# U lows two positions earlier, a longer fill behind the first token tile, and another order of two loads

## The chip, the cores and the metric

The kernel runs on one core of one Trainium2 chip. The metric is the device time of one execution in microseconds. Five engines with instruction queues of their own take part: TensorE (PE; its weight loads are PEld), VectorE (DVE), ScalarE (ACT), GpSimd (POOL) and SyncE (SP). They meet only through semaphores.

## The reference

Two transformer blocks follow each other. The first has two layers over 256 latent and 256 context tokens. Each layer ends in a product-key expert layer (`peer`); the changed lines all lie there:

```python
s = jnp.einsum('bthcd,hckd->bthck', q, sub_keys)          # scores against 128 keys, 8 heads, 2 halves
top_s, top_i = lax.top_k(s, 16)
cand = top_s[..., 0, :, None] + top_s[..., 1, None, :]
best_s, best_j = lax.top_k(cand.reshape(B, T, 8, 256), 16)
expert = i1 * 128 + i2                                     # one of 16384 experts, 128 per token
w = softmax(best_s)
act = gelu(h . u_tab[expert])                              # per token and chosen expert
out = sum(act * w * v_tab[expert])
```

All is float32. D is 1024. In the first layer (`l == 0`) 512 tokens pass through `peer`, in the second (`l == 1`) 256. The second block (feed-forward, windowed attention with a state-space scan, feed-forward) is outside the change.

## The kernel before

**The two ways to an expert.** In layer 0 the first 128 tokens (`b.first = 128`) gather their rows: for each of 128 choices POOL issues an indirect DMA of 128 rows of `peer_u0` (`u_row`, L2100), and VectorE multiplies them with the tokens (`u_row`, L1777, one dot product of 128x1024). All other tokens are done densely: for each of 128 tiles a of 128 experts, TensorE multiplies the whole U tile with all tokens (24 matmuls of width `D` = 384 in layer 0 and 256 in layer 1, `u_product`, L755), ScalarE takes the gelu out of PSUM (L1217), and POOL stores it to `g_scratch` (L2131). This is the **U phase**. The **V phase** behind it multiplies by the routing weights and by the V tiles (L820).

**High and low.** A weight tile is split into two float32r parts. ScalarE casts it (`high`, L973); VectorE, or POOL in some stretches, subtracts the cast from the tile (`low`, on VectorE under L1403, on POOL L2121). The split tiles live in three buffers in layer 0 (`b.ahead` = 2) and four in layer 1 (`b.ahead` = 3): the high of tile a + ahead takes the buffer of tile a - 1 and waits for TensorE to be done with that.

**Positions.** The U phase of 128 tiles is cut into 640 positions, five for each tile, written as a generator `early()` on each engine. `fill(n)` advances it by n. All engines call `fill` with the same numbers, so that every engine has the same positions between the same pieces of the other work. Tile a has the positions 5a to 5a+4:
- TensorE: a quarter of the tile's matmuls (a step of six) at each of 5a to 5a+3, nothing at 5a+4.
- ScalarE: high of tile a + ahead at 5a; gelu of tile a at 5a+4.
- POOL: at 5a+2 the low of tile a + ahead, where it is POOL's; at 5a+3 the row gathers; at 5a+4 the store to `g_scratch`.
- VectorE: at 5a+2 it notes whether the low is its own; dot products of gathered rows at 5a+3; the low at 5a+4.

**The other work of the U phase.** For each token tile t of 128 tokens (4 in layer 0, 2 in layer 1): a *search* (TensorE scores `rt` L782, VectorE the top 16 with max, match_replace and max_index) with 4 fill_a + 2 fill_b positions, in which POOL does the lows (in layer 1 VectorE keeps the odd ones); then VectorE decodes the choices up to the weights WW, with 2 fill_c positions. For t = 0 of layer 0 that is all. For the others TensorE transposes the choices (`ti`, waits for WW, L532), and after another fill_c positions the *quad stage* begins: 32 quads of 4 tokens. For each quad VectorE and ScalarE make one-hots (L1403 and L1408 on VectorE, L1236 and L1241 on ScalarE), TensorE multiplies them (`ow`, four matmuls, L800), ScalarE copies the result into a stage (L1269), with fill_w positions behind each quad. VectorE's one-hots of a quad wait for TensorE's quad two before. The numbers are in `FILLS`; layer 0 has (6, 10, 14, 3), layer 1 (12, 22, 20, 2).

**Rows.** `U_TURNS[a]` names the gathered rows (of 128) that are dealt to tile a in layer 0: tiles from the end of each search to the end of its quad stage. Four buffers hold rows; row k + 4 is asked for when row k is consumed.

**The tail.** After the last quad stage POOL reads back `w_scratch` (`load_w`, 1.5 MB, L2171) and `g_scratch` (`load_g`, L2181) for the V phase.

Of the kernel before, what the change touches and what calls it, by code (L numbers as in the profile page):

```python
# [62 lines left out]
U_ROWS, V_ROWS = 4, 8  # L63


FILLS = ((6, 10, 14, 3), (12, 22, 20, 2))

ACT_TOKENS = (0, 1)
LAG = 3
# [4 lines left out]
def _u_turns():  # L74
    fill_a, fill_b, fill_c, fill_w = FILLS[0]
    search, rest = 4 * fill_a + 2 * fill_b, 3 * fill_c
    tiles, step = [], search + 2 * fill_c
    for t in range(1, 4):
        begin, step = step + search, step + search + rest + 32 * fill_w
        tiles += [a for a in range(128) if begin + (10 if t == 1 else 0) <= 5 * a + 3 < (step if t < 3 else 636)]  # L80
    turns = [[] for _ in range(128)]
    for i, a in enumerate(tiles):
        turns[a] = list(range(128 * i // len(tiles), 128 * (i + 1) // len(tiles)))
    return turns
# [64 lines left out]
def pool_skips(l, a):  # L149

    return l == 1 and a % 2 == 1
# [347 lines left out]
def tensor_program(e, M):  # L499

    pe, act, dve, pool, book = M.pe, M.act, M.dve, M.pool, M.book
    w = Waits(e)
    evacuated = [None] * 8
    kept = set()
    own = {}
# [225 lines left out]
    def peer(l):  # L731
        b = M.peers[l]
        T, HR, D = b.T, b.HR, b.D
        squares(("peer", l), 8, T, lambda k: M.ACC[:, k, 0:T])
        mods(GAP, flush=l == 1)
        ready = ("low", "h", ("peer", l), 7)
        project(("pq", l), W4, 1024, T, HR, lambda k: ("low", "h", ("peer", l), k), lambda m: (act, ("pj", ("pq", l), m)),
                n_first=2)
        if b.first:
            for i in range(2):  # L740
                w.wait_ge(dve, ("h", ("peer", l), 4 * i + 3))
                o = bank(("hx", i), (act, ("hx", i)))
                transposes(o, [M.ACC[:, 4 * i + k, 0:128] for k in range(4)]).then_inc(pe.after(("hx", i)), 1)

        def u_product(a, steps):
            name = ("u", l, a)
            w.wait_ge(dve, ready)
            w.wait_ge(*M.low(name))
            o = bank(("pu", l, a), (act, ("gelu", l, a)))
            kept.add(book.bank[("pu", l, a)])  # L750
            v = M.tile(name)
            pairs = M.three(lambda s, k: v[s][:, k, :], lambda s, k: HR[:, s, k, b.first:T], range(8))
            for n in range(steps):
                for m in range(24 * n // steps, 24 * (n + 1) // steps):
                    ins = e.matmul(o[:, 0:D], pairs[m][0], pairs[m][1], start=(m == 0), stop=(m == 23))  # L755
                if n == steps - 1:
                    ins.then_inc(pe.after(("pu", l, a), ("used", name)), 1)
                yield
            kept.discard(book.bank[("pu", l, a)])

        def early():
            for a in range(128):
                yield from u_product(a, 4)
                yield

        fill_a, fill_b, fill_c, fill_w = FILLS[l]

        filling = early()

        def fill(n):  # L770
            for _ in range(n):
                next(filling, None)

        w.wait_ge(act, ("pj", ("pq", l), 7))
        w.wait_ge(act, ("keys", l))
        quad = 0
        for t in range(T // 128):
            for h4 in range(4):
                o = bank(("rt", l, t, h4), (dve, ("top", l, t, h4)))
                for j in range(4):  # L780
                    h, c = 4 * (h4 // 2) + j, h4 % 2
                    ins = e.matmul(o[:, 128 * j:128 * j + 128], b.qT[64 * c:64 * c + 64, t, h, :],  # L782
                                   b.keys[64 * c:64 * c + 64, h, :], start=True, stop=True)
                ins.then_inc(pe.after(("rt", l, t, h4)), 1)
                fill(fill_a)
            fill(2 * fill_b)
            fill(2 * fill_c)
            if 128 * t < b.first:
                continue
            w.wait_ge(dve, ("ww", l, t))  # L790
            o = bank(("ti", l, t), (act, ("it", l, t)))
            transposes(o, (b.I1, b.I2, b.WW)).then_inc(pe.after(("ti", l, t)), 1)
            fill(fill_c)
            for _ in range(32):
                half = quad % 2
                w.wait_ge(dve, ("oh", l, quad))
                w.wait_ge(act, ("oh", l, quad))
                o = bank(("ow", l, quad), (act, ("stage", l, quad)))
                for j in range(4):
                    ins = e.matmul(o[:, 128 * j:128 * j + 128], b.OH[:, half, 0, j, :], b.OH[:, half, 1, j, :],  # L800
                                   start=True, stop=True)
                ins.then_inc(pe.after(("ow", l, quad)), 1)
                quad += 1
                fill(fill_w)
        for _ in filling:
            pass
        pe.note(("chosen", l))

        for tb in range(D // 128):
            for half in range(2):  # L810
                bank(("y", l, tb, half), (act if half == 0 else dve, ("yout", l, tb, half)), (2 * tb + half,))
        for a in range(128):
            name, x = ("v", l, a), M.AG[(a + 2) % 4]
            v = M.SR[book.buffer.get(name, 0)]
            w.wait_ge(*M.low(name))
            w.wait_ge(dve, ("alow", l, a))
            for tb in range(D // 128):
                for r, c in ((0, 0), (0, 1), (1, 0)):
                    for half in range(2):
                        ins = e.matmul(M.PS[2 * tb + half][:, :], x[:, r, 128 * tb:128 * tb + 128],  # L820
                                       v[:, c, 512 * half:512 * half + 512], start=(a == 0 and (r, c) == (0, 0)),
                                       stop=(a == 127 and (r, c) == (1, 0)), skip_group_check=True)
                if a == 127:
                    ins.then_inc(pe.after(("y", l, tb), ("used", name), ("vused", l, a)), 1)
            if a < 127:
                ins.then_inc(pe.after(("used", name), ("vused", l, a)), 1)
        for m in range(8):
            o = bank(("yt", l, m), (dve, ("xp", l, m)), (m,))
            for tb in range(D // 128):
                w.wait_ge(act if m < 4 else dve, ("yout", l, tb, m // 4))  # L830
            sums = b.Y
            if b.first:
                w.wait_ge(dve, ("vrow", 127))
                sums = [b.sum] + b.Y
            transposes(o, [y[:, 128 * m:128 * m + 128] for y in sums]).then_inc(
                pe.after(("yt", l, m)), 1)
        pe.note(("end", "peer", l))
# [111 lines left out]
def scalar_program(e, M):  # L949

    pe, act, dve, pool, book = M.pe, M.act, M.dve, M.pool, M.book
    w = Waits(e)
    A = M.A
    tiles = [0]
# [211 lines left out]
    def peer(l):  # L1166
# [78 lines left out]
        for t in range(T // 128):  # L1245
# [2 lines left out]
            e.activation(b.WW, b.WW, ACT.Exp).then_inc(act.after(("wexp", l, t)), 1)  # L1248
            fill(2 * fill_c)
            if 128 * t < b.first:  # L1250
                continue
            w.wait_ge(pe, ("ti", l, t))
            t0 = 128 * t - b.first
# [140 lines left out]
def vector_program(e, M):  # L1394
# [356 lines left out]
    def peer(l):  # L1751
# [14 lines left out]
        def u_low(a):  # L1766
            low(("u", l, a), M.u_tile(l, a), ("U", l, a // 2))
# [12 lines left out]
        def early():  # L1780
            for a in range(128):
                yield
                yield
                own = a + b.ahead < 128 and (mine[0] or pool_skips(l, a + b.ahead))
                yield
                for k in U_TURNS[a] if b.first else ():
                    u_row(k)
                yield
                if own:
                    u_low(a + b.ahead)  # L1790
                yield

        filling = early()
# [1 line left out]
        def fill(n, own=True):  # L1795
            mine[0] = own
            for _ in range(n):
                next(filling, None)
# [3 lines left out]
            u_low(a)  # L1802
        for t in range(T // 128):
            choose(l, t, fill, fill_a, fill_b, fill_c)
            t0 = 128 * t - b.first
            if t0 < 0:
                continue
            fill(fill_c)
            for quad in range(t0 // 4, t0 // 4 + 32):
                one_hot(l, quad)  # L1810
                fill(fill_w)
# [270 lines left out]
def gpsimd_program(e, M):  # L2082
# [10 lines left out]
    def peer(l):  # L2093
# [47 lines left out]
        for t in range(T // 128):  # L2141
# [3 lines left out]
            if 128 * t == b.first > 0:  # L2145
                w.wait_ge(dve, ("experts",))
                w.wait_ge(dve, ("top", l, t, 3))
                for k in range(U_ROWS):
                    u_row(k)
            fill(2 * fill_c)  # L2150
            if 128 * t < b.first:
                continue
            fill(fill_c)
            for tb in range(8):
                fill(4 * fill_w)
                n = (128 * t - b.first) // 16 + tb
# [24 lines left out]
            e.dma_start(b.GL[g % 4], M.g_scratch[2 * g:2 * g + 2, :, 0:D].rearrange("a b t -> b a t")).then_inc(  # L2181
                M.g_read[g % 4].after(("g", l, g)), 16)

        fill(5)
        w.wait_ge(pe, ("ow", l, D // 4 - 1))
        w.wait_ge(dve, ("oh", l, D // 4 - 1))
        load_g(0)
        fill(5)
        for i in range(2):
            w.wait_ge(M.w_stored[i], ("w", l, nst - 2 + i))  # L2190
        load_w(0)
        fill(3)
        load_g(1)
        load_w(1)
        fill(5)
# [151 lines left out]
```

## Time and profile before

| | us |
|---|---|
| median of 3 runs | 3488.42 (3487.06 to 3491.65) |
| the profiled execution | 3491.65 |
| its span | 3489.5 |
| U phase of layer 0 | 448 to 1131 |
| V phase of layer 0 | 1131 to 1657 |
| U phase of layer 1 | 1928 to 2401 |
| mean granted TensorE clock | 0.948 of full speed |

A page and several views were taken from one profiled execution. Busy times of engines are of that execution; the end of a matmul is modelled, so a TensorE that is busy throughout may still have small pauses. Every row names an engine, the line of the kernel, output and inputs by the program's names, and the shapes. `[1.82 <-ACT fr L973]` behind a row says that the engine was idle for 1.82 us before it, and what ended that.

### The profile page before, as it was taken

Reading aid. Unit: us, or ns where it says so; the run is one execution under the profiler, and the core shown is the slowest. Engines: PE = TensorE matmul, PEld = TensorE weight load, DVE = VectorE, ACT = ScalarE, POOL = GpSimd, SP = SyncE. Lnnn points to the kernel's source line nnn. Section 1 sums busy time; section 2 is a strip of 40 time slices with the busy share of each in tenths; the row PEclk is TensorE's granted clock in tenths of the full one; section 3 lists DMA queues with packets and bytes.
Section 4 is the critical chain, followed back from the end, with each engine's and each line's share of the span. In section 5 each row is a group of like instructions: output and inputs, shape, how many; then the busy total and the mean of one; then the engine's idle time right before and its main releaser. Section 6 shows DMA issues by size and latency. Waiting matters only on the chain.

```text
span 3489.5 us, 48111 instructions
## 1 busy us (share of the span) xinstructions
PE 3200.3 (92%) x18889; PEld 2755.1 (79%) x18889; DVE 2378.7 (68%) x4697; ACT 1527.2 (44%) x2792; POOL 776.5 (22%) x773
## 2 busy tenths in 40 slices
PE   6897999989999999999798999999999899766898
PEld 4654799989989888888657989899888798624897
DVE  2695479897887788887685878745666645476540
ACT  2334334737556333333534485854444441212430
POOL 0000046555555343441000314121111000000000
PEclk8998999999999999999999999999999999856999
DMA  6386347968789999996376666677888364301443
GB/s 215 99 258 223 103 144 245 340 229 314 256 296 359 362 365 363 365 368 251 97 231 210 204 199 218 212 275 256 289 291 289 134 196 120 113 0 61 129 146 112
DMA packets 355697, 779.47 MB, mean 223 GB/s; under 512 B 18833, under 2 KB 237969, under 8 KB 334865
## 3 DMA queue, kind: packets, MB, share of 16 engines
q1 hardware_dynamic: 274128, 470.32, 39.8%
q0 software_dynamic: 78976, 302.04, 24.1%
q10 hardware_dynamic: 2368, 4.05, 0.3%
q8 instruction: 150, 2.46, 0.3%
q14 instruction: 75, 0.61, 0.1%
HBM read 691.39 MB, written 84.93 MB: 222 GB/s over the span
## 4 chain that ended last, share of the span: by engine, by line
PE 70%; DVE 21%; ACT 7%; DMA 2%; issue 1%; POOL 0%; DVEq 0%; SPq 0%; ACTq 0%; POOLq 0%
PE ps L820 25%; PE ps L755 15%; PE ps L527 14%; PE ps L869 4%; DVE area L1411 3%; DVE fr L1403 3%; PE ps L591 3%; DVE area L1403 3%; PE ps L800 2%; PE ps L578 2%; ACT fr L973 2%; DVE acc L1403 1%; ACT area L1241 1%; PE ps L544 1%; ACT area L1236 1%; DVE area L1407 1%
## 5 line engine op out<-in xcount | busy, mean ns | idle before, releaser
L1403 DVE TENSOR_TENSOR fr<-ring,fr 128x1024 fp32r<-128x1024 f32 x623 | 775.5, 1248 | 650.0 <-ACT fr L973 646.2
L973 ACT CAST fr<-ring 128x1024 fp32r<-128x1024 f32 x678 | 707.3, 1048 | 686.1 <-PE ps L820 485.9
L755 PE MATMUL ps<-fr 128*128 128x384 f32 (+1 forms) x6144 | 964.1, 314 | 12.0 <-DVE fr L1403 12.0
L755 PEld LDWEIGHTS ps<-fr 128*128 128x128 f32 x6144 | 913.9, 192 | 18.2 <-DVE fr L1403 15.5
L820 PE MATMUL ps<-fr 128*128 128x512 f32 x3840 | 873.3, 390 | 4.4 <-DVE fr L1403 4.4
L820 PEld LDWEIGHTS ps<-fr 128*128 128x128 f32 x3840 | 722.2, 188 | 155.1 <-ACT area L1217 4.5
L527 PE MATMUL ps<-fr 128*128 128x256 f32 (+1 forms) x3312 | 482.9, 308 | 31.5 <-DVE fr L1403 31.5
L527 PEld LDWEIGHTS ps<-fr 128*128 128x128 f32 x3312 | 448.9, 194 | 64.8 <-DVE fr L1403 38.5
L2131 POOL DMA_DIRECT2D g_scratch<-area x256 | 144.7, 565 | 767.2 <-ACT area L1217 700.0
L1217 ACT ACTIVATE area<-ps 128x384 f32<-128x384 f32 (+1 forms) x256 | 113.9, 445 | 398.3 <-PE ps L755 392.0
L2121 POOL TENSOR_TENSOR fr<-ring,fr 128x1024 fp32r<-128x1024 f32 x55 | 134.6, 2447 | 455.3 <-ACT fr L973 454.9
L1403 DVE TENSOR_TENSOR area<-area 128x256 f32<-128x256 f32 (+7 forms) x365 | 196.1, 541 | 5.7 <-DMA area<-w_scratch 3.7
L2106 POOL DMA_INDIRECT plain<-in_peer_v,area x128 | 143.4, 1120 | 187.7 <-DVE area L1411 166.8
L800 PE MATMUL ps<-area 128*128 128x128 f32 x1280 | 172.5, 278 | 11.5 <-ACT area L1241 8.7
L800 PEld LDWEIGHTS ps<-area 128*128 128x128 f32 x1280 | 160.9, 191 | 21.0 <-DVE fr L1403 12.2
L1456 DVE RECIPROCAL area<-area 128x256 f32<-128x256 f32 (+1 forms) x19 | 42.9, 2258 | 188.9 <-ACT area L1002 185.0
L2181 POOL DMA_DIRECT2D area<-g_scratch x128 | 94.1, 735 | 338.5 <-DVE fr L1403 307.9
L1411 DVE SCALAR_TENSOR_TENSOR area<-plain,area 128x1024 f32<-128x1024 f32 x127 | 162.4, 1279 | 1.0
L869 PE MATMUL ps<-area,ring 128*128 128x256 f32 x704 | 157.2, 384 | 5.7 <-DMA ring<-in_w_down 4.3
L869 PEld LDWEIGHTS ps<-area,ring 128*128 128x128 f32 x704 | 135.3, 193 | 25.1 <-DMA ring<-in_w_down 4.7
L1411 DVE SCALAR_TENSOR_TENSOR area<-area,vec 128x256 f32<-128x256 f32 (+1 forms) x282 | 154.5, 610 | 0.6
L1241 ACT ACTIVATE area<-area 128x128 f32<-128x128 f32 x320 | 143.6, 512 | 0.0
(178 smaller groups left out, 3238.1 us busy)
## 6 DMA issues: line engine op xcount, KB each, us to landing
ring<-in_peer_uT SPq DMA_DIRECT2D x128, 1024.0 KB
ring<-in_peer_v SPq DMA_DIRECT2D x128, 1024.0 KB
ring<-in_w_mod SPq DMA_DIRECT2D x48, 1024.0 KB
w_scratch<-acc POOLq DMA_DIRECT2D x40, 1024.0 KB
ring<-in_w_ada SPq DMA_DIRECT2D x36, 1024.0 KB
g_scratch<-area POOLq DMA_DIRECT2D x128, 192.0 KB
area<-g_scratch POOLq DMA_DIRECT2D x64, 384.0 KB
area<-w_scratch POOLq DMA_DIRECT2D x16, 1536.0 KB, 10.1
```

What stands on the lines that cost most here:

```text
L527: ins = e.matmul(o, lhs, rhs, start=(n == 0), stop=(n == len(pairs) - 1))
L755: ins = e.matmul(o[:, 0:D], pairs[m][0], pairs[m][1], start=(m == 0), stop=(m == 23))
L800: ins = e.matmul(o[:, 128 * j:128 * j + 128], b.OH[:, half, 0, j, :], b.OH[:, half, 1, j, :], start=True, stop=True)
L820: ins = e.matmul(M.PS[2 * tb + half][:, :], x[:, r, 128 * tb:128 * tb + 128], v[:, c, 512 * half:512 * half + 512], start=(a == 0 and (r, ...
L869: ins = e.matmul(o[:, 0:256], piece[:, k, :], M.F[:, 11 * kh + k, :], start=(kh == 0 and k == 0), stop=(kh == 1 and k == 10))
L973: e.copy(hi, x).then_inc(act.after(("high", name)), 1)
L1241: e.activation(x, x, ACT.Relu, scale=b.iT[:, 3, tok:tok + 1], bias=b.iT[:, 2, tok:tok + 1]).then_inc(act.after(("oh", l, quad)), 1)
L1403: return e.tensor_tensor(o, a, b, op).then_inc(dve.after(*labels), 1)
L1411: return e.scalar_tensor_tensor(out=o, in0=a, scalar=s, in1=b, op0=op0, op1=op1).then_inc(dve.after(*labels), 1)
L2106: e.indirect_dma_start(M.v_rows[k % V_ROWS], None, A["peer_v0"], bass.IndirectOffsetOnAxis(ap=b.idx[:, k:k + 1], axis=0)).then_inc(M.v_row ...
L2121: e.tensor_tensor(v[:, 1, :], M.u_tile(l, c), v[:, 0, :].bitcast(F32), SU).then_inc(pool.after(("low", name)), 1)
L2131: e.dma_start(M.g_scratch[a, :, 0:D], b.GS[a % b.ngs]).then_inc(M.g_stored[a % b.ngs].after(("g", l, a)), 16)
```

## The change

Six edits. (1) In layer 0 fill_c is 13 in place of 14. (2) All engines advance by a third fill_c also behind token tile t = 0 of layer 0, which had two. (3) `_u_turns` counts accordingly. (4) VectorE does its low at position 5a+2, ahead of the dot products of 5a+3, in place of 5a+4; this holds in both layers. (5) and (6) In POOL's tail the waits for `w_stored` stand at the first group, load_w(0) comes right ahead of load_g(0), and the fills between are 8, 5 and 5 in place of 5, 5, 3 and 5.

```diff
-FILLS = ((6, 10, 14, 3), (12, 22, 20, 2))
+FILLS = ((6, 10, 13, 3), (12, 22, 20, 2))
...
-    tiles, step = [], search + 2 * fill_c
+    tiles, step = [], search + rest
...
             fill(2 * fill_c)
             if 128 * t < b.first:
+                fill(fill_c)
                 continue
...
                 yield
                 yield
-                own = a + b.ahead < 128 and (mine[0] or pool_skips(l, a + b.ahead))
+                if a + b.ahead < 128 and (mine[0] or pool_skips(l, a + b.ahead)):
+                    u_low(a + b.ahead)
                 yield
                 for k in U_TURNS[a] if b.first else ():
                     u_row(k)
                 yield
-                if own:
-                    u_low(a + b.ahead)
                 yield
...
             choose(l, t, fill, fill_a, fill_b, fill_c)
+            fill(fill_c)
             t0 = 128 * t - b.first
             if t0 < 0:
                 continue
-            fill(fill_c)
...
-            fill(2 * fill_c)
+            fill(3 * fill_c)
             if 128 * t < b.first:
                 continue
-            fill(fill_c)
...
-        fill(5)
+        fill(8)
+        for i in range(2):
+            w.wait_ge(M.w_stored[i], ("w", l, nst - 2 + i))
         w.wait_ge(pe, ("ow", l, D // 4 - 1))
         w.wait_ge(dve, ("oh", l, D // 4 - 1))
+        load_w(0)
         load_g(0)
         fill(5)
-        for i in range(2):
-            w.wait_ge(M.w_stored[i], ("w", l, nst - 2 + i))
-        load_w(0)
-        fill(3)
         load_g(1)
         load_w(1)
         fill(5)
```

The edit with `if 128 * t < b.first` is made in the same words on TensorE and on ScalarE.

## Rows read from the trace of the kernel before

**Rows 1.** The page: busy us, share of the span, instructions of each engine.

```profile
PE 3200.3 (92%) x18889; PEld 2755.1 (79%) x18889; DVE 2378.7 (68%) x4697; ACT 1527.2 (44%) x2792; POOL 776.5 (22%) x773
```

**Rows 2.** Stretches: length, busy (instructions) PE PEld DVE ACT POOL, clock, DMA.

```profile
597.90:708.70 110.80, 110.80 (x730) 110.42 (x728) 90.71 (x170) 86.98 (x199) 62.91 (x59) 1.00 0.96 339
...
2033.10:2104.70 71.60, 68.75 (x548) 64.76 (x549) 50.52 (x103) 71.23 (x179) 14.80 (x19) 1.00 0.67 215
```

**Rows 3.** Waits of TensorE, U phase of layer 0: total, times, longest us.

```profile
PE ps L532 <- DVE area L1403: 14.7, 3, 5.9
PE ps L755 <- DVE fr L1403: 10.3, 8, 1.8
```

**Rows 4.** Chain of work, quad stage of layer 0: start us, us, what.

```profile
1087.97 0.49 ACT area L1217
1088.46 0.58 ACT area L1236 x2
1089.04 0.77 ACT area L1241 x2
1089.81 0.47 ACT acc L1269
1090.28 0.96 ACT fr L973
...
1091.26 1.23 DVE fr L1403
1092.49 0.60 DVE area L1403
1093.09 0.52 DVE area L1408 x2
1093.61 2.29 DVE area L1777 x4
```

**Rows 5.** The same chain, TensorE: a quad after a wait, steps, a quad.

```profile
1053.70 1.16 PE ps L800 x8
1054.86 3.13 PE ps L755 x18
1057.99 0.89 PE ps L800 x8
```

**Rows 6.** VectorE in order of time, the same stage as rows 4.

```profile
1087.11 0.69 DVE L1403 TENSOR_TENSOR area<-con,area 128x512 f32<-128x512 f32 x1
...
1091.26 1.23 DVE L1403 TENSOR_TENSOR fr<-ring,fr 128x1024 fp32r<-128x1024 f32 x1 [1.82 <-ACT fr L973]
```

**Rows 7.** Chain of work, quad stage of layer 1, ScalarE: a high, a later copy.

```profile
2055.78 0.94 ACT fr L973
...
2059.94 0.47 ACT acc L1269
```

**Rows 8.** VectorE in order of time there: its low behind that high.

```profile
2056.76 1.22 DVE L1403 TENSOR_TENSOR fr<-ring,fr 128x1024 fp32r<-128x1024 f32 x1 [1.03 <-ACT fr L973]
```

**Rows 9.** Layer 0, search of t = 2, in order of time: lows of both engines.

```profile
710.28 2.39 POOL L2121 TENSOR_TENSOR fr<-ring,fr 128x1024 fp32r<-128x1024 f32 x1
710.67 3.08 DVE L1403 TENSOR_TENSOR fr<-ring,fr 128x1024 fp32r<-128x1024 f32 x1
```

**Rows 10.** The chain in the first search of layer 1, one low of VectorE.

```profile
1948.98 2.91 DVE fr L1403
```

**Rows 11.** The chain from the U phase of layer 0 into its V phase.

```profile
1115.55 12.86 DMA area<-w_scratch
...
1130.81 524.72 PE ps L820 x2304
```

**Rows 12.** Three stretches around waits of TensorE before `ti`; columns as rows 2.

```profile
779.00:790.90 11.90, 6.52 (x24) 6.20 (x23) 10.38 (x17) 0.66 (x2) 4.93 (x4) 0.57 0.89 316
...
760.00:779.00 19.00, 14.08 (x76) 13.12 (x77) 18.73 (x22) 5.41 (x8) 10.64 (x10) 1.00 0.76 249
981.00:995.70 14.70, 11.29 (x57) 11.12 (x57) 13.72 (x22) 3.51 (x6) 9.88 (x8) 0.88 0.82 293
```

More of the change, by code:

```diff
@@ L1804, in peer @@
             choose(l, t, fill, fill_a, fill_b, fill_c)
+            fill(fill_c)
             t0 = 128 * t - b.first
```

## The prediction

> **What bounds the kernel now.** I read the page first: TensorE is busy for 92% of 3489.5 us [rows 1], and the chain that ended last runs mostly through its matmuls. The changed lines touch only the two U phases (448 to 1131 us in layer 0, 1928 to 2401 us in layer 1), so I took the busy times of stretches next. In the first quad stage of layer 0 TensorE never rests, 110.80 of 110.80 us, with VectorE busy for 82% of them; the other two are like it. In the quad stages of layer 1 ScalarE is the full one, 71.23 of 71.60 us [rows 2]. Outside the quad stages TensorE waits for VectorE: 14.7 us for WW at the three transposes `ti`, 10.3 us for U lows [rows 3]. Those 25 us are about all that could be won in layer 0.
>
> **The quad stage of layer 0, position by position.** I use "a" for a U tile whose five positions begin where a quad begins (every third tile is such). Its high half is late for a reason that the chain shows: after the last matmul of tile a-1 (time 0 below) ScalarE does the gelu (0.49), its part of the next quad's one-hots (0.58 + 0.77), the copy of the quad (0.47) and only then the cast of U tile a+2 (0.96). VectorE can start that low at 3.31, and the one-hot behind it ends at 3.31 + 1.23 + 0.60 + 0.52 = 5.66 [rows 4]. TensorE moves on faster: the quad's four matmuls 0.89, three U steps 3.13 (18 matmuls), so it is at the next quad at 4.02 [rows 5]. Before, this hurts nobody: VectorE has begun that next quad's one-hots at 1087.11, does a dot product behind them, and then waits 1.82 us at the low of position 5a+4 [rows 6]; the wait is paid from idle time.
>
> **The change part by part.**
> *The low moves from position 5a+4 to 5a+2 (layer 0).* VectorE issues in program order, so whatever lies behind the low waits with it: now the one-hots of the quad at 5a+3, then the dot products of 5a+3. TensorE reaches that quad at 4.02 and its one-hots come at 5.66 plus 0.04 for the signal: a stall of 1.68. A quad that TensorE had to wait for takes 1.16 instead of 0.89 [rows 5], so 1.93 with the restart, in each period of 15 positions (3 U tiles, 5 quads; 16.98 now: 5 x 0.89 + 12 steps of 1.044).
> Following the period on: tile a ends at 7.9, the high of the next one is ready at 7.9 + 0.49 + 0.96 = 9.37, its low ends at 10.5 and its dot products (2.29 for two, 1.145 each [rows 4]) come ahead of the one-hots of the fourth quad. With one dot product these end at 12.8, with two at 13.99; TensorE is there at 12.95 (13.4 if the first tile had two). So two dot products in the middle tile cost 1.04 + 0.25 more. In the third tile two of them push back the copy ahead of the next late high by 0.9, one costs nothing. New U_TURNS deals 128 rows over 82 tiles (85 before), and in the three quad stages the first tile of a period has two rows in 13 of 19 cases, the middle one in 11 of 19, the third in 9 of 19. A period costs 1.93 + 1.04 + 0.25 = 3.22 more with two in the middle tile, otherwise 1.93, or 2.38 where the first tile has two (its one-hots for the third quad then end at 9.14, where TensorE is at 8.95, and there is a restart); 2.24 on average. The sum: 11 x 3.22 + 8 x 2.24 + 9 x 0.9 = 61 us. I take +60 us. Bounds: if only the stall at the second quad is paid, without restarts, 19 x 1.68 = 32 us; if VectorE were not held at all, 0.
> VectorE has the time for its work in either order: 5 x 1.12 for one-hots, 3 x 1.145 for lows and 4.7 x 1.145 for dot products are 14.4 us of a period. What fails is the order. The waits for gathered rows should not grow: a row is asked for when the row four before it is consumed, and the distance grows with the period.
> All of it hangs on one thing: that nothing behind a waiting low starts on VectorE. In the trace it idles for 1.82 us at the low [rows 6] with one-hots behind it whose inputs are there.
> The Trainium skill (PSUM — Partial Sum Buffer, section "Engine vs sequencer instructions") says that the queues of ScalarE, VectorE and GpSimd are strict first-in, first-out. By that rule the quad stages of layer 0 lose the 32 to 61 us worked out above; if an instruction could pass a waiting one they would lose nothing. The rule speaks against this change, and the trace agrees with it.
>
> *Layer 1 quad stages.* There ScalarE sets the pace. From the end of a high (2056.72) to its copy of the quad that will stand behind the low (2059.94) it takes 3.2 us [rows 7]; VectorE, released at 2056.76 [rows 8], ends the low and the one-hots 1.23 + 1.12 later, at 2059.11, TensorE's quad with a restart takes 1.16 [rows 5], and the copy could start at 2060.3 to 2060.45. So ScalarE is held 0.4 to 0.5 us for each tile, where before VectorE's low stood behind those one-hots. 128 positions in the two stages are 25.6 tiles: +12 us. Bounds 0 (covered by the pauses ScalarE already makes) and 15.
>
> *Search and WW in layer 0.* From the scores of a token tile to WW, VectorE is the slower one, and TensorE waits up to 5.9 us at `ti` [rows 3]. A low that comes earlier there frees TensorE earlier, but TensorE then waits longer at `ti`: the end is VectorE's. VectorE's own work up to WW changes by one low more and two rows fewer in t=1 (-1.2 us), two rows fewer in t=2 (-2.3), nothing in t=3. In t=2 a low that ran against one of POOL's (3.08 us instead of 1.23 [rows 9]) is no longer there: -1.9. Against that, fill_c 13 takes 2 + 1 + 2 steps of TensorE out of that shadow (5 x 1.04 = +5.2). The stretch between `ti` and the first quad has five rows and two or three lows ahead of the one-hots in place of 3 to 5 and three: +1.5. The third fill_c of t=0 adds 9 steps there and takes them from places later on; t=0 ends with TensorE full, so it only moves work. Sum +1.3 us, bounds -8 and +6.
>
> *Search in layer 1.* One low more ahead of WW in t=1: +1.2 us. VectorE's lows that ran against POOL's cost 2.59 to 3.28 us here, six on the chain [rows 10]; I can't tell whether two positions earlier they meet more or fewer of them. Six fewer would be -10, six more +10; I take 0.
>
> *The tail.* load_w(0) keeps its position (628) behind the g_scratch store of tile 124; it only loses load_g(0) ahead of it. It lands 12.86 us later, and V matmuls start 2.4 us after that, at 1130.81 [rows 11]. The load of w_scratch still decides; load_g(0), now 0.7 us behind it on POOL, can land last: +0.5 us, bounds -1 and +2. In layer 1 no wait stands at that place.
>
> **The sum.** 60 + 12 + 1.3 + 1.2 + 0.5 = +75 us. The profiled execution took 3491.65 us (span 3489.5, the rest lies around it), 3.2 above the median of 3488.42. So 3566 for an execution like it, 3563 against the median; I say 3562.
>
> **The rivals.**
> *The stalls are only the bare ones* (chance 0.22). If the middle and third tiles absorb their dot products because TensorE, stalled once, is late for everything else, the sum is 32 + 5 = +37: 3525 us. For it: VectorE is idle for a fifth of the stage. Against it: each later low waits for a high that is late by the same amount.
> *The clock falls on top* (chance 0.12). TensorE would rest about 3 us of each 20. In 19 us in which it waited for four U lows, 1.8 us at most [rows 3], the granted clock stayed at 1.00. In the 11.9 us with the wait at `ti` of t = 2 it was 0.57, in the 14.7 us with that of t = 3 0.88, between its two levels of 2.4 and 1.2 GHz [rows 12]. A fall of the smaller kind loses 14.7 x 0.12 = 1.8 us; one in each of 19 periods would be +34, so 3596 us. Against it: the new waits are near 2 us, and those did not bring one about.
> The Trainium skill (TensorE: Matmul & The Clock Gate, section "HAM oscillation — how this bites in real kernels") describes a kernel whose recurring waits put it back to the low clock at every turn. The trace shows that for its long waits only.
> *The low is not late in its new place, and its earliness pays* (0.10). This ends on the other side. If VectorE came to position 5a+2 with the next one-hots already done, only the gains would be left: 10.3 us of waits for lows [rows 3] and 1.9 of the collision, so 3476 us. It decides if the high were ready by 4.02 - 1.23 - 1.12 = 1.67 us after tile a-1 ends; it is ready at 3.29, and ScalarE's order is not changed.
> *The change does nothing that can be measured* (0.05): the quad stages lose 10 to 20 us, and fewer collisions and an earlier V phase give them back: 3488.
> The forecast has 0.51.
>
> **Range.** 3515 to 3592: from a little under the bare stalls to near the clock's case; the faster and the unchanged case and a part of the clock's, some 2 in 10, are left out. A measurement of this kernel can tell 0.2% (7 us) from no change. Slower by more than that: 0.51 + 0.22 + 0.12 = 0.85; within it 0.05; faster 0.10.
>
> **What would show it.** In the quad stages of layer 0: TensorE busy for some 85% instead of 100%, with 50 us or more of waits of the L800 matmuls on VectorE's one-hots, the first quad behind the late low waiting about 1.7 us, and each stage 18 to 20 us longer. VectorE should show the same idle time in front of U lows. In layer 1, ScalarE's copy waiting 0.4 us or so for TensorE at each tile and stages 5 to 6 us longer. The waits at `ti` remain at 5 to 7 us each. V phases, attention and the second block unchanged. I would be wrong if VectorE's one-hots lead TensorE by a quad behind the low, if the middle tile's dot products lie in waits already counted, or if the collisions in layer 1's search change by more than a few.

## The result

The changed kernel takes 3578.12 us (median of 4 runs, 3572.33 to 3581.07), the kernel before 3489.07 us (4 runs): ratio 1.0259, 95% interval 1.0245 to 1.0273. It is 89 us slower. Forecast were 3562 us, a range of 3515 to 3592 us, and "slower" with 0.85. The profiled execution spans 3576.8 us, against 3489.5 before.

Where the 87 us of the two spans lie, by the first and last matmul of each stretch:

| stretch | before, us | changed, us | difference | forecast |
|---|---|---|---|---|
| three quad stages, layer 0 | 105.7 + 106.8 + 106.5 | 128.3 + 128.3 + 126.2 | +63.8 | +60 |
| rest of that U phase | 358.5 | 361.1 | +2.6 | +1.3 |
| last U matmul to first V matmul | 4.5 | 8.4 | +3.9 | +0.5 |
| two quad stages, layer 1 | 72.5 + 72.2 | 80.7 + 80.0 | +16.0 | +12 |
| rest of that U phase | 327.2 | 325.5 | -1.7 | +1.2 |
| all that the change doesn't touch | 2335 | 2338 | +3 | 0 |

The two quad stages of layer 1 lie outside the prediction's bounds for them (0 to 15 us), and so does the way from the last U to the first V matmul (-1 to +2).

Busy times of the same kind of stretches after the change (columns as in [rows 2]); the first row is the whole of the first quad stage of layer 0, the second the first of layer 1:

```profile
613.20:741.40 128.20, 111.95 (x707) 105.88 (x706) 90.92 (x171) 83.37 (x190) 61.04 (x57) 1.00 0.85 285
...
2101.70:2182.40 80.70, 67.43 (x558) 65.00 (x558) 49.74 (x105) 73.10 (x178) 14.78 (x19) 1.00 0.61 193
```

TensorE was busy for all of the stage in [rows 2] and is for 87% now. VectorE has the same work (90.9 us against 90.7) in more time, so it is no busier: no engine is full any more. The granted clock is 1.00 as before. ScalarE, which set the pace in layer 1, is busy for 73 of 80.7 us.

What TensorE waits for in the U phase of layer 0 after the change (total, times, longest us; compare [rows 3]):

```profile
PE ps L801 <- DVE area L1410: 49.5, 60, 2.0
PE ps L532 <- DVE area L1405: 25.9, 3, 9.0
PE ps L755 <- DVE fr L1405: 2.7, 5, 1.1
```

L801 and L1410 are L800 and L1408 of before; in each run's views the lines stand up to two further on than before. The first row is new: 60 waits for one-hots. With 0.27 us for the restart after each they are 49.5 + 16.2 = 65.7 us, an estimate that meets the +63.8 of the table. The second and the third row show a stall that moved: waits for lows fell by 7.6 us, those for WW rose by 11.2. The three waits at `ti` are now 8.9, 8.0 and 9.0 us.

The chain of work in a quad stage of layer 0 after the change (start us, us, what), which answers to [rows 4]:

```profile
871.23 0.49 ACT area L1218
871.72 0.58 ACT area L1237 x2
872.30 0.77 ACT area L1242 x2
873.08 0.47 ACT acc L1271
873.54 0.96 ACT fr L974
...
874.52 1.23 DVE fr L1405
875.75 0.60 DVE area L1405
876.35 0.53 DVE area L1410 x2
...
876.92 1.16 PE ps L801 x8
878.08 1.07 PE ps L755 x6
...
879.17 0.49 ACT area L1218
879.66 0.94 ACT fr L974
...
880.63 1.22 DVE fr L1405
881.85 2.29 DVE area L1779 x4
884.14 0.61 DVE area L1405
884.75 0.52 DVE area L1410 x2
...
885.32 1.16 PE ps L801 x8
```

These are the two loops of the prediction. The gelu starts 0.02 us after the last matmul of the tile (871.21); VectorE's one-hots end at 876.88, 5.67 us later (forecast 5.66), and TensorE takes up the quad at 876.92. Then the middle tile, with two dot products (2.29 us) between its low and the one-hots of the fourth quad: TensorE starts that at 885.32, 8.40 us after the second quad (forecast 13.99 - 5.66 = 8.33, from one-hots to one-hots). Before, the chain of the third quad stage mostly ran from one piece of TensorE to the next; VectorE's one-hots stood in it only on the way to gathered rows that came late (read from 1000 to 1106 us).

In layer 1 one tile looks so, in order of time:

```profile
2126.10 1.05 ACT L974 CAST fr<-ring 128x1024 fp32r<-128x1024 f32 x1
...
2127.18 1.22 DVE L1405 TENSOR_TENSOR fr<-ring,fr 128x1024 fp32r<-128x1024 f32 x1 [2.68 <-ACT fr L974]
...
2128.32 0.68 DVE L1405 TENSOR_TENSOR area<-con,area 128x512 f32<-128x512 f32 x1
...
2128.93 0.60 DVE L1410 TENSOR_SCALAR area<-con,area 128x128 f32<-128x128 f32 x2
...
2129.58 1.16 PE L801 MATMUL ps<-area 128*128 128x128 f32 x8 [0.97 <-ACT area L1237]
...
2130.77 0.59 ACT L1271 COPY acc<-ps 128x512 f32<-128x512 f32 x1 [0.42 <-PE ps L801]
```

VectorE stands idle for 2.68 us with one-hots behind the low (1.03 in [rows 8]); TensorE starts right behind VectorE's scalars (2128.93 + 0.60), and ScalarE, the engine that sets the pace, waits 0.42 us for it. The profile names an activation of ScalarE (L1237) as what ended TensorE's wait. That one belongs to the next quad; the last input of this one came from VectorE at 2129.53. A named releaser has to be checked by its time and its quad.

A hold of 0.42 us for each tile would make 11 us, and the stages grew by 16. The chain of two tiles shows the rest (start us, us, what):

```profile
2116.68 1.15 PE ps L801 x8
...
2117.86 0.59 ACT acc L1271
...
2122.09 1.16 PE ps L801 x8
2123.25 0.73 PE ps L755 x6
...
2124.00 0.38 ACT area L1218
...
2129.59 1.16 PE ps L801 x8
```

In the first of the two tiles only the copy waits: 0.41 us, and it takes 0.59 us in place of 0.47. In the second the gelu (L1218) waits as well, for the six U matmuls that stand behind the late quad. It ends at 2124.38; ScalarE's own work would have let it end at 2123.61. Together that is 0.53 + 0.77 = 1.3 us for two tiles, an estimate from these rows; measured are 2 x 0.63. ScalarE's waits for TensorE at the copy are 11.1 us in the two stages, in 25 waits, and were 0.4 us before.

### The profile page after: what moved, and what is told of

Read it like the earlier page. It is cut to its first block, busy times and chain, and to the rows that moved or that the text cites. A ratio compares the mean times of both kernels' runs of the same rounds, so it can differ in the third digit from the quotient of the medians.

```text
span 3576.8 us, 48109 instructions
## 1 busy us (share of the span) xinstructions
PE 3210.0 (90%) x18889; PEld 2748.3 (77%) x18889; DVE 2373.4 (66%) x4698; ACT 1530.9 (43%) x2792; POOL 756.7 (21%) x772
## 4 chain that ended last, share of the span: by engine, by line
PE 67%; DVE 23%; ACT 9%; issue 1%; DMA 1%; POOL 0%; SPq 0%; DVEq 0%; ACTq 0%; POOLq 0%
PE ps L821 24%; PE ps L527 14%; PE ps L755 13%; PE ps L870 4%; DVE fr L1405 4%; DVE area L1405 3%; DVE area L1413 3%; PE ps L591 3%; ACT fr L974 3%; PE ps L801 3%; PE ps L578 2%; DVE acc L1405 1%; PE ps L544 1%; ACT area L1237 1%; DVE plain L1779 1%; DVE area L1779 1%
## 5 line engine op out<-in xcount | busy, mean ns | idle before, releaser
L1405 DVE TENSOR_TENSOR fr<-ring,fr 128x1024 fp32r<-128x1024 f32 x624 | 766.5, 1232 | 760.2 <-ACT fr L974 758.5
L1218 ACT ACTIVATE area<-ps 128x384 f32<-128x384 f32 (+1 forms) x256 | 112.3, 439 | 387.0 <-PE ps L755 378.5
L801 PE MATMUL ps<-area 128*128 128x128 f32 x1280 | 177.8, 282 | 81.3 <-DVE area L1410 52.1
L801 PEld LDWEIGHTS ps<-area 128*128 128x128 f32 x1280 | 157.3, 191 | 106.6 <-DVE area L1410 105.0
L1271 ACT COPY acc<-ps 128x512 f32<-128x512 f32 x160 | 92.4, 578 | 113.8 <-PE ps L801 113.8
```

What stands on the lines that cost most here:

```text
L1218: e.activation(b.GS[a % b.ngs], ps(("pu", l, a))[:, 0:D], ACT.Gelu).then_inc(act.after(("gelu", l, a)), 1)
L1405: return e.tensor_tensor(o, a, b, op).then_inc(dve.after(*labels), 1)
```

## The experiments

Stages are read as in the table above.

**1. The low put back in the changed kernel.**

```diff
-                if a + b.ahead < 128 and (mine[0] or pool_skips(l, a + b.ahead)):
-                    u_low(a + b.ahead)
+                own = a + b.ahead < 128 and (mine[0] or pool_skips(l, a + b.ahead))
                 yield
                 for k in U_TURNS[a] if b.first else ():
                     u_row(k)
                 yield
+                if own:
+                    u_low(a + b.ahead)
                 yield
```

> The changed kernel with one edit undone: VectorE's low is back at position 5a+4 behind the dot products; fill_c 13, the third fill of t = 0, the row dealing and the tail order stay as changed. Theory (the order of low and one-hots costs about 80 of the 89 us, the tail 4, the rest little): 3488 to 3500 us. Rival (the fills and the new dealing of rows, 82 tiles in place of 85, carry a large part): above 3515 us. Quad stages of layer 0 back to about 106 us each.

Measured: 3503.19 us, ratio 1.0044 (1.0027 to 1.006). Quad stages 108.4, 106.8 and 108.2 us in layer 0, 72.5 and 72.2 in layer 1. The order of the low accounts for 75 of the 89 us: that much goes when it alone is put back. The time is 3 us above the expected range: the counts cost more than I thought (experiment 6).

**2. The low moved in one layer alone, in the kernel before.** In the loop of VectorE `u_low` is called at position 5a+2 if `own and l == 0` (or `l == 1`), at 5a+4 otherwise.

> The kernel before with the low moved to position 5a+2 in layer 0 alone. Theory: the three quad stages get 20 to 23 us longer each, +60 to +68 us in all, 3549 to 3557 us. Rival (only the bare stall at the quad behind the late low): +32 to +37 us.

Measured: 3564.88 us, ratio 1.0218 (1.0201 to 1.0235). Its U phase of layer 0 is 67.3 us longer, the quad stages 126.2, 128.6 and 127.0 us. The U phase is at the upper end of what was expected and the whole time 8 us beyond; stretches that the edit doesn't touch were longer in this run by some 6 us.

> The kernel before with the low moved to position 5a+2 in layer 1 alone. Theory: ScalarE is held at each of 25.6 tiles, +12 to +16 us, 3501 to 3505 us. Rival (the pauses ScalarE makes anyway cover it): +0 to +3 us.

Measured: 3509.19 us, ratio 1.0061 (1.0044 to 1.0078). The U phase of layer 1 is 16.9 us longer, with 80.7 and 80.0 us for its quad stages. The pauses of ScalarE do not cover it. The whole time is 4 us above what was expected. Both layers are shown to pay, and their quad stages add up to those of the whole change.

**3. The tail's order alone, in the kernel before.** The waits for `w_stored` first, then load_w(0) and load_g(0), both at position 628.

> The kernel before with the tail's order alone: waits for the stores first, load_w(0) at its old position 628 and load_g(0) right behind it. Theory of the prediction: load_g(0) lands last, +0.5 us. Second theory, from the trace of the changed kernel (the V phase starts 8.4 us after the last U matmul in place of 4.5): if the order of the two loads does that, +4 us; if the late store of w_scratch does, which stands behind row gathers that VectorE's late dot products release, +0 to +1 us here.

Measured: 3489.05 us, ratio 1.0005 (0.9994 to 1.0015); last U to first V matmul 4.9 us in place of 4.5. The order of the loads costs nothing that can be measured. In the changed kernel POOL stood there as follows (order of time):

```profile
1182.42 1.21 POOL L2161 DMA_DIRECT2D w_scratch<-acc  x1
1183.94 1.01 POOL L2101 DMA_INDIRECT area<-in_peer_u,area  x1 [0.31 <-issue]
1184.94 0.57 POOL L2132 DMA_DIRECT2D g_scratch<-area  x1
1190.92 0.54 POOL L2171 DMA_DIRECT2D area<-w_scratch  x1 [5.41 <-DMA g_scratch<-area]
```

ScalarE's last copy had started at 1176.26 and was done by 1176.9, yet POOL issued the store of it only at 1182.42, behind row gathers that waited for dot products; 5.41 us of waiting for stores follow. In the kernel before the store stood right behind that copy, and the load waited for no store:

```profile
1106.72 1.21 POOL L2161 DMA_DIRECT2D w_scratch<-acc  x1 [0.39 <-ACT acc L1269]
...
1115.55 0.54 POOL L2171 DMA_DIRECT2D area<-w_scratch  x1
```
 With the counts alone (experiment 6) the V phase starts 3.1 us late too, and there the chain has the store, then the load:

```profile
1120.17 11.63 DMA w_scratch<-acc
...
1132.35 7.95 DMA area<-w_scratch
```

So what is late in the tail is the store, not the load. The counts are the larger part of it. They end the last quad stage at position 620 of 640, where it was 618 (83 + 3 x 179 and 72 + 3 x 182), while the load stays at 628. From the last quad's matmul to the last U matmul it is 18.7 us in the changed kernel and with the counts alone, and 20.8 us in the kernel before and with the low moved in layer 0 alone. That last one starts its V phase only 1.2 us late; its store is issued at 1175.93, right behind the copy, and its load waits for no store.

**4. Only what stands behind the low counts: two cuts.** First the dot products over 128 of 1024 columns, in the changed kernel and in the one before.

```diff
-            e.scalar_tensor_tensor(out=x, in0=x, scalar=1.0, in1=b.hx, op0=M_, op1=M_,
+            e.scalar_tensor_tensor(out=x[:, 0:128], in0=x[:, 0:128], scalar=1.0, in1=b.hx[:, 0:128], op0=M_, op1=M_,
                                    accum_out=b.dot[:, k:k + 1]).then_inc(dve.after(("urow", k)), 1)
```

> The changed kernel with the dot products of gathered rows over 128 of their 1024 columns (the rest of the products is left out; gathers unchanged). Theory: without time for dot products only the quad behind the late low stalls, 1.93 us a period: quad stages of layer 0 at 117 to 119 us in place of 128. Rival (VectorE's load as such, not the order): they fall back to 106 us, as in the kernel before.

> The control: the kernel before with the dot products over 128 of 1024 columns. TensorE is full in the quad stages already, so they stay at 105 to 107 us; the waits before the transposes and for lows in layer 0 (25 us) fall to under 10 us, so some 15 to 20 us less in all, near 3472 us.

Measured, one run each, with most of each dot product left out: 3520.43 us with quad stages of 118.7, 119.8 and 117.6 us; and 3470.03 us with 105.7, 106.8 and 105.8 us. The difference of the two is 37.8 us in the three stages. The waits of TensorE for one-hots in the U phase of layer 0, changed order:

```profile
PE ps L801 <- DVE area L1410: 31.4, 19, 1.7
```

As many waits as periods, 19, 1.65 us each, 1.7 at most; forecast were 19 of 1.68 and, with the restart, 36.7 us. So the part of the bare stall is 37 us, and the dot products between a late low and the one-hots make the remaining 26 of 64.

Then the low at 5a+3, with the quad at that position ahead of it and the dot products still behind.

> The changed kernel with the low at position 5a+3, ahead of the dot products: the quad at 5a+3 now has its one-hots ahead of the low, the dot products stay behind it. Theory (both things behind the low count; worked through a period with two dot products in first and third tile it comes to 18.7 us in place of 20.2 and 16.98): quad stages of layer 0 near 118 us, 3545 to 3555 us with layer 1 partly mended. Rival (only one-hots behind the low matter): quad stages back to 108 us, near 3505 us.

Measured: 3540.34 us, ratio 1.0142 (1.0125 to 1.0159); quad stages 121.4, 120.1 and 119.2 us in layer 0, 76.1 and 75.4 in layer 1. Some 42 us stay in layer 0, though the one-hots of the second quad are ahead of the late low again. Not all one-hots are: those of the fourth quad still stand behind the middle tile's low, where they stood ahead of it before (in the chain of this run that low starts at 867.28, two dot products and the one-hots follow, and TensorE takes the quad at 871.97). By themselves they stall nobody, since the cut with short dot products shows one wait a period, at the second quad. With both cuts the rival, that only one-hots behind the low matter, falls. My number was 2 us short for each stage and 5 us too high for the whole.

**5. An earlier high.**

```diff
-            for a in range(b.ahead):
+            for a in range(b.ahead + 1):
                 u_high(a)
             for a in range(128):
-                if a + b.ahead < 128:
-                    u_high(a + b.ahead)
                 for _ in range(4):
                     yield
+                if a + b.ahead + 1 < 128:
+                    u_high(a + b.ahead + 1)
                 if a == 127:
```

> The changed kernel with one edit on ScalarE: the cast of each U tile's high half stands at position 5a+4 of the tile before, ahead of that tile's gelu, in place of position 5a behind gelu, one-hots and copy. VectorE's order stays as changed. Theory (the low is harmful only because its high comes 3.3 us after the buffer is free; at 0.98 the one-hots behind the low end at 3.35, ahead of TensorE's 4.02): the stall at the second quad goes, some 14 us remain in layer 0 where middle and third tiles have two dot products, layer 1 loses its 14 us: 3510 to 3525 us. Rival (VectorE is short of time in this order whatever ScalarE does): above 3560 us.

Measured: 3539.9 us, ratio 1.0148 (1.0131 to 1.0165): 38 us of the 89 come back through an edit on ScalarE alone, so the lateness of the high is a cause and not VectorE's load alone. But the time is 15 us above the range that I expected: the quad stages of layer 0 are 116.6, 118.4 and 114.5 us (+30.5, expected +14), those of layer 1 77.6 and 75.6. The chain shows what I had left out:

```profile
869.75 1.17 PE ps L801 x8
...
870.94 0.59 ACT acc L1271
871.53 0.95 ACT fr L974
...
872.51 1.23 DVE fr L1405
873.73 1.14 DVE plain L1779 x2
874.87 0.60 DVE area L1405
875.48 0.53 DVE area L1410 x2
...
876.05 1.16 PE ps L801 x8
```

For the third tile of a period position 5a+4 of the tile before lies behind the fourth quad, so this high still waits for that quad's copy (870.94). The edit frees the first tile and leaves the third.

> The control for high_early: the kernel before with ScalarE's cast of the high half at position 5a+4 of the tile before. TensorE is full in the quad stages of layer 0 and ScalarE in those of layer 1, and VectorE ends WW no sooner. Theory: within 4 us of the kernel before. Rival (the early cast itself slows the gelu, the stores and the tail): +5 to +15 us, which would then be a part of what high_early did not give back.

Measured: 3494.3 us, ratio 1.0008 (0.9999 to 1.0018). In the order of before the earlier high changes no more than 0.2% of the time, though not every stretch stays: the U phase of layer 0 is 5.5 us longer (2.5 of them in its quad stages) and the first quad stage of layer 1 takes 75.5 us in place of 72.5. That 3 us may be a part of what the edit did not give back in layer 1; in layer 0 it is a small one against 30.5.

**6. The counts and the dealing of rows.**

> The kernel before with the counts alone: fill_c 13, third fill behind t = 0, rows dealt over 82 tiles; low and tail order as before. The run with the low put back came to +14 us. Theory: that is this part, from row gathers that VectorE waits for (28 us in place of 12) and from a V phase that starts 3 us later: +8 to +14 us. Rival (chance between builds, whose unchanged stretches differ by up to 8 us): 0 to +3.

Measured: 3503.93 us, ratio 1.0032 (1.0022 to 1.0042). The edit is the diff of fill_c, the third fill and `_u_turns`, nothing else. The theory holds in kind: the U phase of layer 0 is 8.2 us longer (5.5 in the quad stages) and the V phase starts 3.1 us later. VectorE waits for gathered rows (total, times, longest us) in this kernel:

```profile
DVE area L1779 <- DMA area<-in_peer_u,area: 19.1, 9, 7.3
DVE plain L1779 <- DMA plain<-in_peer_u,area: 12.8, 9, 3.5
```

31.9 us, and 12.4 us in the kernel before. In the changed kernel as a whole it is 4.0 us: its slower quad stages let the gathers keep up, so what these waits cost in the quad stages is hidden there by the larger loss.

> The kernel before with three tiles fewer in the dealing of rows (the first of each decode stretch: 25, 59, 96), so 128 rows over 82 tiles; all counts as before. If the dealing carries the loss of the counts: +4 to +10 us, with quad stages of layer 0 some us longer and more waits for gathered rows. If not: -2 to -5, as four rows fewer stand ahead of WW.

Measured: 3487.13 us, ratio 0.9988 (0.9979 to 0.9997). The dealing over 82 tiles alone is no loss. Its quad stages are longer (109.9, 108.8, 105.7), but the stretches between them shorter by the dot products that left. What makes the counts cost 11 to 14 us (by the ratio and by the medians) is then the third fill and fill_c 13 together with that dealing; I did not part these two.

> The kernel before with no rows dealt to tiles ahead of WW: 15 tiles fewer, 128 rows over 70. VectorE does 22 dot products fewer ahead of WW, 25 us, of which TensorE could get back its 25 us of waits as far as they are there: -15 to -20 us if the gathers keep up. They go into quad stages whose transfers are at 0.95 of the engines' time; each gets some 7 rows more, 3.6 MB, 10 us at the 337 GB/s that stage moves. If transfers bind, quad stages grow by 5 to 10 us each: -5 to +12 us in all. I expect the second.

```diff
+    tiles = [a for a in tiles if a not in (25, 26, 27, 28, 59, 60, 61, 62, 63, 64, 96, 97, 98, 99, 100)]
     turns = [[] for _ in range(128)]
```

Measured: 3477.92 us, ratio 0.9966 (0.9953 to 0.9979), 12 us faster than the kernel before and 100 us faster than the changed one. The waits before the transposes and for lows are gone (total, times, longest us):

```profile
PE ps L801 <- DVE area L1409: 10.6, 12, 2.2
...
PE ps L533 <- DVE area L1404: 1.7, 2, 1.5
...
PE ps L756 <- DVE fr L1404: 0.8, 1, 0.8
```

and the DMA engines are busy for 0.97 to 0.99 of the quad stages (before 0.94 to 0.96):

```profile
990.00:1095.00 105.00, 101.66 (x659) 99.94 (x658) 88.46 (x163) 75.21 (x169) 73.10 (x60) 1.00 0.99 352
```

Quad stages are 110.8, 110.7 and 111.3 us, 4 to 5 us longer each, less than I feared, and the other stretches give back 28 us. Whether the transfers or VectorE's added dot products make these 4 to 5 us is not shown. I had expected -5 to +12.

## Why the prediction was right, and where its sizes were off

- *VectorE issues in program order, so a late low holds the one-hots behind it.* Shown: moving the low alone, one layer at a time, gives the loss of the quad stages (experiment 2: +62.8 of +63.8 us, +16.0 of +16.0), putting it back leaves 4.4 us of it (1), about what the counts alone cost there (5.5).
- *The bare stall, 1.68 us and 1.93 with the restart, once in each of 19 periods.* Shown almost to the number: 19 waits, 31.4 us, 37.8 us of stage time against 36.7 (4).
- *Dot products behind the low, 24 us.* 26 us by the difference. The rival of the bare stalls alone (3525 us) falls with it.
- *Layer 1, 0.4 to 0.5 us for each tile.* The mechanism is the one in the trace, ScalarE waits 0.42 us at the copy. The stages grew by 16 us, 0.63 us a tile, 8 us each and not 5 to 6. The term that was too small is the hold of ScalarE: the prediction followed it to the start of the copy alone. The copy after a wait takes 0.12 us longer, and in every second tile the gelu is held too, by the U matmuls behind the late quad.
- *`ti`: the wait moves, the end stays.* Right in the end: lows -7.6 us, WW +11.2, the rest of the U phase +2.6 us where +1.3 was forecast. The sign given for it, waits of 5 to 7 us at `ti`, was not: they are 8 to 9 us.
- *The tail, +0.5 us.* This step missed, +3.9 us. I had looked at the order of the two loads (nothing, experiment 3) and took the store of the last quads as done long before. That store stands on POOL behind row gathers, and these wait for dot products. With the counts alone the V phase is 3.1 us late, with the low moved in layer 0 alone 1.2: the larger part comes from the last quad stage ending two positions nearer to the load, which the prediction did not count.
- *The search of layer 1.* +1.2 forecast, -1.7 measured, inside its bounds; it can't be told from the spread of stretches that nobody touched.
- *The clock.* It stayed at 1.00 in all quad stages, with sixty waits of 2 us at most. That rival falls.
- *What the counts do.* I had +1.3 us for them with the search; alone they cost 11 to 14 us (ratio 1.0032). "The waits for gathered rows should not grow" holds in the changed kernel, for the reason given (4.0 us, 12.4 before), and only there: without the slower stages they are 31.9 us. So the 5.5 us that the counts cost in quad stages by themselves don't show, and that this term came out near is owed in part to the larger loss beside it.
- *The whole.* 3562 us were forecast and 3578 measured. The larger terms were all too small (layer 0 by 4 us, layer 1 by 4, the tail by 3, the U phase's rest by 1), and 3 us lie in stretches that the change doesn't touch; the search of layer 1 alone went the other way. The sum is no case of large errors that cancel.

## What to carry to other kernels

An instruction that waits for a late input should stand as late as its own consumer allows on an in-order engine: here the low had about 7 us of slack at its consumer and the one-hots behind it had none (an estimate: before, TensorE takes that tile up 4 x 0.89 + 8 x 1.044 = 11.9 us after time 0 of the prediction, and the low ends at 4.54). Before moving one, write down when its input comes and when the next instruction behind it is needed, one period long; the difference is the stall: 1.68 us forecast and 1.65 measured in layer 0. Then follow the stall to the next engines, as layer 1 shows, where two thirds of the loss were in sight and a third stood behind the copy. And look at every queue behind the moved work too: the tail was late through a store that waits on a third engine. Work that can be dealt freely (here the dot products) went better where the engine had idle time, with DMA engines busy for 0.95 of it, than on the stretch where that engine decides.

## What the runs showed that I had not expected

- Stretches with the same instructions differ from run to run of different builds: from the end of the V phase of layer 0 to the U phase of layer 1 it took 270.3 us in one and 281.4 us in another, with no edit there. Differences of a few us must be read by stage, not from the whole time.
- With transfers at 0.97 to 0.99 of the engines' time (351 to 355 GB/s) the quad stages grew by 4 to 5 us only, 14 us in all; VectorE's 32 waits for gathered rows, 41.5 us in all, were mostly covered.
